# Prompt attention with keys on partitions and single-pass context products, in an eight-core decoder step

## The diff under test

Scores are computed with keys on partitions and queries on the free axis, so probabilities come out ready for the context product. The causal mask becomes two extra rows of keys and queries and a triangular product in float32r. The softmax maximum is taken over tiles on VectorE, turned by two transposes, reduced, and subtracted in PSUM by three float32r products; the sum comes from columns of ones beside the latents. Five key tiles and the meta tokens are multiplied as float32r in three products (high x high, high x low, low x high) with 258 columns; the three tiles seen by one query block stay float32, for two heads in the two halves of the array. Contexts are divided and turned back by four transposes for each pair of heads. The projections of the new tokens put their two output halves side by side in the array. The first inputs come in smaller pieces on two queues, and the order of a few early steps differs.

```diff
             def scores(hd):
-                for a in range(0, P * NK, 512):
-                    nc.tensor.matmul(flat[:, at + a:at + a + 512], qT[:, hd, 0:OWN], kT[:, hd, a:a + 512], start=True, stop=True)
+                bank, q = score_bank(hd), qT[:, hd, BLOCK * (hd % 2):BLOCK * (hd % 2) + P]
...
+                nc.tensor.matmul(ps[:, bank, 0:P], ident_r[:], tri[:, BLOCK * (hd % 2):BLOCK * (hd % 2) + P], start=True, stop=False,
+                                 skip_group_check=True)
+                for t in range(4):
+                    last = nc.tensor.matmul(ps[:, bank, t * P:(t + 1) * P], kT[:, hd, t * P:(t + 1) * P], q, start=False, stop=False,
+                                            skip_group_check=True)
+                last.then_inc(S["score"], 1)
+                for n, t in enumerate((4, META_TILE)):
+                    nc.tensor.matmul(both(ps[:, bank + 1, :], hd)[:, n], kT[:, hd, t * P:(t + 1) * P], q.rearrange("p (a n) -> p a n", a=2),
+                                     start=n == 0, stop=False, skip_group_check=True)
+                for n, t in enumerate(RESTS):
+                    at = rest_at(hd) + BLOCK * n
+                    last = nc.tensor.matmul(ps[:, bank + 1, at:at + BLOCK], kT[:, hd, t * P:(t + 1) * P],
+                                            q[:, second_at(hd):second_at(hd) + BLOCK], start=False, stop=False, skip_group_check=True)
...
-            def turn_probs(hd):
-                for kt in range(NK):
-                    nc.tensor.transpose(ps[:, 5 + kt // 4, (kt % 4) * P:(kt % 4 + 1) * P], prow[:, hd % 2, kt * P:(kt + 1) * P], ident[:])
+            def turn_maxima(hd):
+                for n in range(2):
+                    last = nc.tensor.transpose(ps[:, 2, n * P:(n + 1) * P], mx[:, hd % 2, n, :], ident[:])
+                last.then_inc(S["m_t"], 1)
+            def shift(hd):
+                pe.wait_ge(S["top"], hd + 1)
+                less = top[:, hd:hd + 1].broadcast_to([P, P])
+                nc.tensor.matmul(ps[:, bank, :].rearrange("p (t n) -> p t n", t=4), less, ident_r[:].unsqueeze(1).broadcast_to([P, 4, P]),
+                                 start=False, stop=True, skip_group_check=True)
...
+            def contexts(hd):
+                for t in BOTH:
+                    at = P * min(t, SEEN_BY_BOTH)
+                    for low in range(2):
+                        nc.tensor.matmul(ps[:, context_bank(hd), 0:AUG], pT[:, hd // 2 % 2, hd % 2, at:at + P], values(t, low),
+                                         start=t == 0 and not low, stop=False, skip_group_check=True)
+            def low_contexts(hd):
+                for t in BOTH:
+                    nc.tensor.matmul(ps[:, context_bank(hd), 0:AUG], p_low[:, hd % 3, at:at + P], values(t, 0),
+                                     start=False, stop=False, skip_group_check=True)
+            def rest_of_contexts(pair):
+                for n, t in enumerate(RESTS):
+                    for hd in (2 * pair, 2 * pair + 1):
+                        q = second_at(hd)
+                        last = nc.tensor.matmul(ps[q:q + BLOCK, context_bank(hd), 0:AUG], p_rest[:, pair % 2, hd % 2, BLOCK * n:BLOCK * (n + 1)],
+                                                c_keys[:, t, 0:AUG], start=False, stop=t == NK - 1, skip_group_check=True)
...
+            for hd in range(H - 1):
+                scores(hd + 1)
+                contexts(hd)
+                if hd % 2 == 0 and hd:
+                    turn_contexts(hd // 2 - 1)
+                turn_maxima(hd + 1)
+                low_contexts(hd)
+                shift(hd + 1)
+                if hd == 3:
+                    turn_sample_maxima()
                 if hd % 2:
+                    rest_of_contexts(hd // 2)
...
             def exponential(hd):
-                nc.scalar.activation(prow[:, hd % 2, :], prow[:, hd % 2, :], ACT.Exp, bias=ntop[:, hd:hd + 1],
-                                     accum_out=den[:, hd:hd + 1]).then_inc(S["exp"], 1)
+                for out in (out, p_full):
+                    nc.scalar.activation(out[:, 0:4 * P], ps[:, bank, :], ACT.Exp).then_inc(S["exp"], 1)
+                    nc.scalar.activation(out[:, 4 * P:6 * P].rearrange("p (t a n) -> p t a n", t=2, a=2), both(ps[:, bank + 1, :], hd), ACT.Exp
+                                         ).then_inc(S["exp"], 1)
+                nc.scalar.activation(p_rest[:, hd // 2 % 2, hd % 2, :], ps[:, bank + 1, rest:rest + 3 * BLOCK], ACT.Exp).then_inc(S["exp"], 1)
...
             def keys_and_queries(p):
+                    for half, k in itertools.product(range(2), range(3)) if i == 0 else ((n % 2, n // 2) for n in range(6)):
+                        to = HALF * half * i
+                        last = nc.tensor.matmul(ps[to:to + r, 2 + half, 0:4 * QK], qlT[:, k, at:at + r],
+                                                w_uq[:, k, half * 4 * QK:(half + 1) * 4 * QK], start=k == 0, stop=k == 2)
...
-            sp.dma_start(w_raw[:, 0, :], A["w_lat"][:, 0, :]).then_inc(S["cols_in"], 16)
-            sp.dma_start(x_raw[:, 0, SOON:XCOLS], A["xT"][:, 0, SOON:XCOLS]).then_inc(S["late_in"], 16)
+            sp.dma_start(w_raw[:, 0, 0:KVR], A["w_lat"][:, 0, 0:KVR]).then_inc(S["wq_in"], 16)
+            sp.dma_start(x_raw[:, 0, SOON:MID], A["xT"][:, 0, SOON:MID]).then_inc(S["late_in"], 16)
+            sp.dma_start(x_raw[:, 0, MID:XCOLS], A["xT"][:, 0, MID:XCOLS]).then_inc(S["last_in"], 16)
+            act.dma_start(cols[:], A["cols"]).then_inc(S["cols_in"], 16)
+            act.dma_start(w_raw[:, 0, KVR:LAT], A["w_lat"][:, 0, KVR:LAT]).then_inc(S["w0_in"], 16)
```

More of the change, by code:

```diff
@@ L65 @@
 NK = 1 + NOTHER
-KEYS = P * NK + META
+META_TILE = NK
+KEYS = P * (NK + 1)
+ROWS = QK + 2
+NEW_AT = OWN + BLOCK
+QCOLS = NEW_AT + NNEW
+AUG = KV + 2
 SEEN_BY_BOTH = 1 + (BLOCK * (CORES - 1) + P - 1) // P
@@ L90 @@
 NG = NPAGE // GT
+HIGH_SLOT = 1
+TWICE = P * (SEEN_BY_BOTH + 1)
+FULL_AT = 26624
 def w1_tile(f):
@@ L357, in _ @@
                     sp.wait_ge(*used(i - SLOTS))
+                if i == T_O + 2:
+                    assert [(T_O + n) % SLOTS for n in (2, 3, 4)] == [HIGH_SLOT, HIGH_SLOT + 1, HIGH_SLOT + 2]
+                    sp.wait_ge(S["pv"], H // 2)
                 sp.dma_start(slot(i), A["stream"][i]).then_inc(ring_in[i % SLOTS], 16)
@@ L792, in contexts, with turn_contexts @@
+            def turn_contexts(pair):
+                pe.wait_ge(S["ctx_n"], 2 * pair + 2)
                 if pair:
-                    pe.wait_ge(S["ctx_c"], pair)
+                    pe.wait_ge(S["ctx_c"], 3 * pair)
                 else:
[L795 to L798, removed]
-                    if pair == H // 2 - 1 and rc:
-                        turn_sample_context()
-                    out = ps[:, 7, 2 * P * rc:2 * P * (rc + 1)].rearrange("p (h n) -> p h n", h=2)
-                    for kt in range(NK):
-                        lo = 0 if kt < SEEN_BY_BOTH else BLOCK
-                        nc.tensor.matmul(out[:, :, lo:P], c_keys[:, kt, rc * P:(rc + 1) * P], pT[:, pair % 2, kt, :, lo:P],
-                                         start=kt == 0, stop=False)
-                    last = nc.tensor.matmul(ps[:, 7, 2 * P * rc:2 * P * (rc + 1)], c_meta[:, rc * P:(rc + 1) * P],
-                                            pT_meta[:, pair % 2].rearrange("p h n -> p (h n)"), start=False, stop=True)
@@ L808, in contexts, with turn_sample_maxima @@
-                last.then_inc(S["pv"], 1)
+                    pe.wait_ge(S["s_sq"], NPAGE)
+                    pe.wait_ge(S["s_sum"], NPAGE)
+                for of in range(2):
+                    for rc in range(2):
+                        last = nc.tensor.transpose(ps[:, 5, (2 * of + rc) * P:(2 * of + rc + 1) * P], ctx_n[:, of, rc * P:(rc + 1) * P], ident[:])
+                last.then_inc(S["ctx_t"], 1)
+            def turn_sample_maxima():
+                pe.wait_ge(S["s_lmax"], 2)
+                nc.tensor.transpose(ps[0:HQ, 2, 2 * P:3 * P], s_lmax[:], ident[:]).then_inc(S["s_spread"], 1)
@@ L836, in _ @@
                     s_page(GT * g + j)
+                    if g == 0 and j == 0:
+                        s_rotary(0)
                     if j == 1 and g + 1 < NG:
                         s_turn(g + 1)
-                    if g == NG - 1 and j in (0, 2):
-                        pe.wait_ge(S["s_ropec"], NG)
-                        scores(j // 2)
-                        meta_scores(j // 2)
+                    if g == NG - 1 and j == 0:
+                        scores(0)
+                    if g == NG - 1 and j == 1:
+                        turn_maxima(0)
+                    if g == NG - 1 and j == 2:
+                        shift(0)
                 if g + 1 < NG:
                     s_rotary(g + 1)
-            scores(2)
-            pe.wait_ge(S["s_sq"], NPAGE)
-            pe.wait_ge(S["s_sum"], NPAGE)
-            for hd in range(H):
-                if hd == H - 1:
-                    sample_context(range(0, NPAGE // 2))
```

(139 more changed lines are left out.)

321 lines of the change are left out of this document (179 added, 142 removed).

## The program it belongs to

```python
def prompt_attention(q, c_kv, k_r, w_uk, w_uv, g_kn_nope, g_kn_rope):
    k = mla_keys(c_kv, k_r, w_uk, g_kn_nope, g_kn_rope)
    v = jnp.einsum('btr,rhv->bthv', c_kv, w_uv)
    ...
        s = jnp.einsum('bqhd,bkhd->bhqk', qi, k, preferred_element_type=jnp.float32) * SCALE
        s = jnp.where(k_pos[None, :] <= q_pos[:, None], s, -jnp.inf)
        p = jax.nn.softmax(s, axis=-1).astype(v.dtype)
        return jnp.einsum('bhqk,bkhv->bqhv', p, v)
```

## Baseline

| | |
|---|---|
| time, median of 3 runs | 397.72 us (397.7 to 399.42) |
| profiled execution: its own time, span of its slowest core | 398.15 us, 396.3 us |
| spans of the eight cores | 395.5 to 396.3 us, granted clock 1.000 on all |
| TensorE busy | 381.4 us, 96% of the span |
| VectorE, ScalarE, GpSimd busy | 172.4, 143.8, 40.8 us |
| TensorE's share of the chain that ended last | 85% |
| TensorE's waits on data after the first product, summed, over 0.3 us each | 4.1 us, in 8 waits |
| VectorE, maximum and sum of the sample's 128 x 2112 probabilities | 3.8 and 3.9 us |
| VectorE, maximum over 128 x 1040 of one head; sum over 128 x 512 in 8 parts | 1.23 us; 0.68 us |
| ScalarE, 128 x 512 out of PSUM | 0.57 to 0.60 us |

### Profiler output for the unedited kernel

One profiled execution on the slowest core, in us unless ns is written; L12 is line 12 of the kernel. 1 busy time (PEld: TensorE's weight loads), 2 busy tenths in 40 slices (PEclk: granted clock), 3 DMA queues, 4 the chain that ended last, 5 costly groups with the idle time before them and its releaser, 6 DMA issues.

```text
span 396.3 us, 7127 instructions; the slowest of 8 cores (395.5 to 396.3 us)
## 1 busy us (share of the span) xinstructions
PE 381.4 (96%) x2865; PEld 352.6 (89%) x2865; DVE 172.4 (44%) x393; ACT 143.8 (36%) x293; POOL 40.8 (10%) x74
## 2 busy tenths in 40 slices
PE   2999999999999999999998999999999999999996
PEld 2999999768998999998676676899999999999996
DVE  1577686257554666667758474332100000000002
ACT  4666313247567665554584461012100000000000
POOL 0040125222724000100000000000000000000000
PEclk9999999999999999999999999999999999999999
DMA  7997299986442860000000000079899999999961
GB/s 180 304 259 251 72 272 328 306 281 167 138 109 75 213 216 2 0 2 2 1 0 2 0 2 0 0 210 308 257 279 278 286 282 286 291 288 276 287 184 56
DMA packets 20112, 66.87 MB, mean 169 GB/s; under 512 B 2480, under 2 KB 4048, under 8 KB 19952
## 3 DMA queue, kind: packets, MB, share of 16 engines
q1 hardware_dynamic: 18320, 60.97, 51.7%
q0 software_dynamic: 1760, 5.45, 5.3%
HBM read 65.59 MB, written 0.82 MB: 168 GB/s over the span
## 4 chain that ended last, share of the span: by engine, by line
PE 85%; DVE 6%; ACT 4%; issue 2%; DMA 1%; SPq 0%; DVEq 0%; ACTq 0%
PE ps L902 15%; PE ps L911 15%; PE ps L617 7%; PE ps L501 7%; PE ps L733 6%; PE ps L734 5%; PE ps L804 5%; PE ps L884 4%; PE ps L564 2%; PE ps L578 2%; PE ps L817 2%; PE ps L514 2%; PE ps L597 2%; PE ps L659 2%; DMA w_raw<-in_w_lat 1%
## 5 line engine op out<-in xcount | busy, mean ns | idle before, releaser
L902 PE MATMUL ps<-hg,ring 128*128 128x136 f32 x512 | 64.4, 279 | 0.0
L911 PE MATMUL ps<-z,ring 128*128 128x136 f32 x512 | 64.2, 279 | 0.0
L902 PEld LDWEIGHTS ps<-hg,ring 128*128 128x128 f32 x512 | 61.6, 190 | 0.0
L911 PEld LDWEIGHTS ps<-z,ring 128*128 128x128 f32 x512 | 61.5, 190 | 0.0
L1582 DVE SCALAR_TENSOR_TENSOR z<-ps,rstd_h 128x136 f32<-128x136 f32 x32 | 9.5, 299 | 100.3 <-PE ps L902 100.3
L1187 ACT ACTIVATE z<-z 128x136 f32<-128x136 f32 x32 | 10.0, 316 | 102.7 <-PE ps L911 101.3
L617 PE MATMUL ps<-xg,ring 128*128 128x136 f32 (+1 forms) x320 | 42.6, 286 | 0.6 <-DVE c_sm L1258 0.6
L617 PEld LDWEIGHTS ps<-xg,ring 128*128 128x128 f32 x320 | 40.3, 190 | 2.6 <-issue 1.9
L1141 ACT ACTIVATE s_sq<-ps 128x512 f32<-128x512 f32 x32 | 19.0, 597 | 27.1 <-PE ps L734 22.1
L804 PE MATMUL ps<-pT,c_keys 128*128 128x256 f32 (+1 forms) x128 | 24.6, 345 | 0.4 <-DVE pT L1464 0.4
L804 PEld LDWEIGHTS ps<-pT,c_keys 128*128 128x128 f32 x128 | 21.2, 190 | 3.5 <-issue 1.5
(11 more groups left out here) (243 smaller groups left out, 672.5 us busy)
## 6 DMA issues: line engine op xcount, KB each, us to landing
ring<-in_stream SPq DMA_DIRECT2D x95, 512.0 KB, 6.2
x_raw<-in_xT SPq DMA_DIRECT2D x7, 552.0 KB, 8.0
w_raw<-in_w_lat SPq DMA_DIRECT2D x8, 336.0 KB, 9.1
w_uq<-in_w_uq SPq DMA_DIRECT2D x1, 1152.0 KB, 12.4
x_own<-in_xT SPq DMA_DIRECT2D x1, 544.0 KB, 7.4
wq<-in_w_uk SPq DMA_DIRECT2D x1, 512.0 KB, 12.5
wpm<-in_w_pool_map SPq DMA_DIRECT2D x1, 512.0 KB
mask<-in_mask SPq DMA_DIRECT2D x1, 512.0 KB, 4.0
```

What stands on the lines that cost most here:

```text
L902: last = nc.tensor.matmul(ps[:, 3 + f % 3, 0:TOK], slot(w1_tile(f))[:, k * P:(k + 1) * P], hg[:, k, :], start=k == 0, stop=k == KD - 1)
L911: last = nc.tensor.matmul(ps[:, j // 3, (j % 3) * TOK:(j % 3 + 1) * TOK], slot(w2_tile(f))[:, j * P:(j + 1) * P], z2[:, f % 2, :], start=f ...
```

## Timing with the edit

The edit saved 2.6% of the run time.

The kernel after the change takes 387.91 us against 397.92 us: a ratio of 0.9739, interval 0.9709 to 0.977, so about 10 us less. Times here are of executions whose cores all show a granted clock of 0.99 or more; one more execution of the kernel after, with four cores at 0.81 to 0.82, took 451.05 us. The profiled execution has a span of 386.0 us on its slowest core (before 396.3); all cores lie between 385.5 and 386.0 us, at a granted clock of 0.999 to 1.000.

A forecast was written before the change was run, and what follows sets the result against it. The prediction took TensorE, busy 96% of the span, to bound the kernel. Attention minus 4 us, new tokens minus 2.7, first product minus 0.8 and reordered steps minus 1.5 summed to minus 9: 388.5 us, between 384.5 and 393.5.

The forecast's parts named there:

- TensorE bounds the kernel, so the change is worth what it takes out there: Whole kernel: TensorE is busy 96% of the span and carries 85% of the chain, so its time taken out counts.
- A head of attention would cost 5.9 us of TensorE instead of 6.7: Attention, products of each head: 5.9 us instead of 6.7, so 47 us instead of 53.6 for eight heads.
- Short float32r products might be dear, 2 us: Attention, triangle and part of the shift: 2 us added for short float32r products whose price no row shows.
- Waits in attention, 3 us instead of 2.4: Attention: 3 us of waits, before about 2.4, as VectorE must reduce, subtract and divide for each head.
- the attention term: Attention, products, reserve for short products and waits together: 56 to 52 us, minus 4 us.
- The way to the other side: the maximum's round trip is not covered, 2 us a head: Attention, rival: other products do not cover the maximum's round trip, 2 us a head, about 402 us; slower had chance 0.05.
- New tokens in halves of the array, 2.7 us: New tokens' projections: queries at 3.9 us and keys at 1.8 us take about half in halves of the array, minus 2.7 us.
- First product 0.8 us earlier: Start of the kernel: smaller pieces on two queues bring the first product from 7.06 to about 6.2 us, minus 0.8.
- Waits of the reordered steps, 1.5 us: Early steps: reordering takes most of three waits of 0.4 to 0.7 us, first page's work covers the rotary, minus 1.5.

## Looking back

### Why the prediction was right, and which of its terms were off

The main cause of the 10 us is TensorE time, products and waits, taken out of a program that TensorE bounds, in two parts of like size. With everything but the attention changed the kernel took 392.8 us; with the attention as well it took 387.9. So attention is worth 4.9 us, and the steps ahead of it the rest: 5.3 us by the ends of the slowest cores. The forecast of 9 us was close to the 10 measured in part because errors cancelled: the attention stage lost 6.0 us and not 4, and 1.2 us that the forecast left out came back in other stages.

**TensorE bounds the kernel, so the change is worth what it takes out there.** Right. TensorE carried 85% of the chain before and 92% after, and MLP and output product run as they did: the lead of 10.6 us at the output product is one of 10.3 us at the end.

**A head of attention would cost 5.9 us of TensorE instead of 6.7.** Nearly right. Between starts of the same steps a head costs 2.06 to 2.15 us of scores, 2.34 of contexts in float32r, 0.73 for its half tiles, 0.5 of shift and some 0.3 of transposes, 6.0 us; before it was 1.9, 3.63 and 1.1, 6.6 us. From the first scores to the value product the time divides so:

| us | before | after | float32 contexts, round trip covered |
|---|---|---|---|
| products of eight heads | 52.7 | 47.9 | 50.9 |
| waits, by distances | 3.4 | 2.3 | none |
| pages and the sample's products in between | 13.9 | 13.9 | 13.9 |
| whole stage | 70.0 | 64.0 | 64.7 |

The products fell by 4.8 us, and the forecast, with its reserve for short products, had 4.6.

**Short float32r products might be dear, 2 us.** Mis-sized: about 1.2 us came, and not because the products are short. These rows of the kernel after show it:

```profile
178.00 0.22 PE L823 MATMUL ps<-tri,ident_r 128*128 128x128 f32 x1
178.06 1.10 PE L826 MATMUL ps<-qT,kT 98*128 98x128 f32 x8
...
183.88 0.25 PE L860 MATMUL ps<-ident_r,top 128*128 128x192 f32 x1
183.97 0.34 PE L799 MATMUL ps<-wqh,s_ch 128*128 128x320 f32 x1
```

The triangle with 128 columns holds TensorE for 0.06 us, the part of the shift with 192 columns for 0.09 us: the price by columns of the long ones (512 columns in 0.23 us). In other places the same products stand further apart: the triangle holds 0.08 us behind a shift and 0.16 to 0.17 us behind half tiles, and the whole shift takes 0.50 to 0.61 us at seven heads instead of 0.43. That is 0.4 and 0.8 us in eight heads. What makes the difference was not tested.

**Waits in attention, 3 us instead of 2.4.** Mis-sized, and the larger error of the attention term. They were 2.3 us by distances: 1.3 us for the low parts of the first head and 1.0 us before the maxima of the fourth head, which VectorE reached late because of the sample's own maximum. The profile's idle time, 0.8 and 0.7 us, is counted from the modelled end of the product before and is smaller. The forecast took the 2.4 us of the kernel before from such idle times; by distances they were 3.4 us (0.3, 0.4, 1.5 and 1.2). Most of them are on the copies of turned probabilities out of PSUM:

```profile
PE ps L776 <- DVE pT L1464: 1.6, 2, 1.4
PE ps L804 <- DVE pT L1464: 0.4, 1, 0.4
```

So waits fell by 1.1 us where 0.6 us more were forecast. The wait of 1.5 us stood behind the sample's maximum, one VectorE instruction of 3.8 us; the kernel after takes that maximum in two of 2.0 us, which was not run alone.

**The way to the other side: the maximum's round trip is not covered, 2 us a head.** It did not come true, but the mechanism is real. With float32 contexts in place of the three float32r products, and no low products behind the transposes of the maxima, the kernel took 394.2 us, and each of seven heads waited for VectorE's reduction: 0.76 us more from the transposes to the next product. With the same float32 contexts and two of their six products moved into that gap it took 389.1 us. So the products of low probabilities earn their place twice: three float32r products cost 2.34 us a head where one float32 product costs 2.66, and the last of the three fill the round trip. Once it is filled otherwise, the triple products are worth only 0.8 us from the first scores to the value product, 1.2 us by the times (389.1 to 387.9, intervals overlapping): they save 3.0 us of products and cost 2.3 us of waits that the other kernel does not have.

Against the kernel before, that kernel with float32 contexts still saves 5.3 us in the attention stage: 1.8 us of products and 3.4 us of waits. By rows, nine transposes of probabilities a head, 1.1 us, gave way to two of maxima and half of four of contexts, about 0.3 us, plus 0.5 us of shift; meta tokens cost 0.44 us a head where they cost 0.62 us as a product of 16 rows; scores cost 0.2 us more. The larger part is the waits, most of which were on copies of turned probabilities. The layout with keys on partitions removes those copies, but it was not run apart from the sample's maximum in two pieces, so how the 3.4 us divide between the two is not shown.

The Trainium skill, page "FP8 and Floating Point Precision", section "TensorE Precision Notes", says that true float32 takes four passes through the array. This trace comes near to it: a float32 product of 258 columns takes 0.44 us (2.66 us for six), a float32r product of that size 0.13 (1.54 us for twelve), so 3.5 times as long rather than 4; for the price the measured ratio is the one to use.

**New tokens in halves of the array, 2.7 us.** Right for the products, 2.8 us (5.73 to 2.93), too much for the time: with that part undone the kernel took 389.9 us, 1.9 us more. The projections ended 2.7 us earlier, and 0.6 us was lost to two short waits on VectorE, which evicts a gate projection and normalises the new tokens' heads. The Trainium skill, page "TensorEngine Tiling (Array Packing)", section "Theoretical Speedup", gives a speedup of up to 2 times where a dimension is at most 64, here the 48 rows of each output; the trace agrees, 5.73 to 2.93 us is 1.96 times. The same trick for the three half tiles of the contexts brought nothing: 1.45 us for two heads, and 1.4 us before (12 records at 0.116 us), where the columns of the unseen query block had been left out already.

**First product 0.8 us earlier.** Mis-sized twice, and the errors cancelled, which is luck. It started 2.45 us earlier on the slowest cores and 1.7 us earlier by the medians of eight, with columns and the first weights on two queues instead of one. But the second chunk's weights landed 0.5 us earlier only. VectorE shows it, in the kernel before and then after:

```profile
11.91 0.31 DVE L1374 TENSOR_SCALAR xg<-x_raw,cols 128x168 f32<-128x168 f32 x1 [0.99 <-DMA w_raw<-in_w_lat]
```
```profile
11.37 0.31 DVE L1505 TENSOR_SCALAR xg<-x_raw,cols 128x168 f32<-128x168 f32 x1 [2.48 <-DMA w_raw<-in_w_lat]
```

TensorE had caught up with the transfers: it waits 0.9 us for the low parts of the second chunk's weights, and its lead fell to 1.11 us at the third chunk (0.9 us by the medians). With the old order of first inputs the kernel took 388.4 to 389.7 us, about 1.1 us more; about half of that is on every core, the rest one late core in some executions.

**Waits of the reordered steps, 1.5 us.** Right in kind, too small in size: of three waits of 0.4 to 0.7 us in the projections and at the first page, one of 0.2 us is left. The lead grew by 5.2 us from the third chunk to the first page; 2.2 us of that go with the new tokens' halves, 0.5 us is rotary product that only moved into the pages, and about 2.5 us are left for this term. That is a remainder; it wasn't run alone.

**Left out of the sum.** The pages run 0.6 us longer with the new attention in the program: 57.2 us from the first page's first product to the first scores, and 56.6 us with everything but attention changed, for the same products. It isn't the splitting of the latents between the pages, since without it it was 57.2 us too. Its cause stays open. The transposes of the last contexts stand inside the value product and cost it another 0.6 us (4.67 to 5.26). These two take back 1.2 of the attention stage's 6.0 us, which is why attention as a whole is worth 4.9.

### What to carry to other kernels

In a kernel that TensorE bounds, price each step by the distance between starts, and read what a removed wait or product is worth at the next step that has a wait of its own: 2.45 us at the first product were 1.11 us two chunks later, and 2.8 us of projections were 2.1 to 2.2. Count waits by distances between starts too: the profile's idle times had 2.4 of 3.4 us. A product that stands between a transpose and the reduction's answer is worth its price plus the round trip that it hides, so try the order before the arithmetic: moving two products won back 5 us of 6.2, where three float32r products for one float32 product won about 1. Halves of the array pay where both halves were computed with idle output rows before, and not where the unused part had been cut from the columns.

### What the runs showed of the hardware that was not expected

- float32r products of 128 and 192 columns can cost as little as 0.06 and 0.09 us from start to start, no more by the column than one of 512; behind products of another kind the same two cost up to 0.17 us.
- At the start products of 288 columns stand 0.24 us apart and later on 0.13 us, though the granted clock reads 1.00 throughout. On the slowest cores the closer spacing came at 12.6 us before and at 10.4 us after; on all eight it came between 10.8 and 12.6 us before and between 7.7 and 11.7 us after. So the slow stretch moved forward with the earlier first product, but not at a fixed distance from it: two cores of the kernel after whose first products start at 4.61 and 4.82 us reach the closer spacing at 10.43 and 7.73 us.
